# Feed-forward input product as seven half-depth block products, with the h tiles kept in DRAM

### Which function is being tuned?

```python
D_MODEL, D_FF, FF_K, DEPTH = 1024, 2816, 3, 2
...
def conv_ffn(x, buf, w_in, conv_w, w_out):
    h = x @ w_in
    gate, up = h[..., :D_FF], h[..., D_FF:]
    gate, buf_new = causal_dwconv(gate, conv_w, buf)
    return (jax.nn.silu(gate) * up) @ w_out, buf_new
...
        x = layer_norm(ALPHA * x + y, ln_mix_g[i], ln_mix_b[i])
        y, ffb = conv_ffn(x, ff_buf[i], w_ff_in[i], ffconv_w[i], w_ff_out[i])
        ffs.append(ffb)
        x = layer_norm(ALPHA * x + y, ln_ff_g[i], ln_ff_b[i])
```

### What does the change do?

In 19 of the 22 gate/up pairs of each layer, the pair is one product of a 2 x 2 block weight matrix (gate and up by two halves of the depth) with a 2 x 2 block x (two depth halves by two column halves of 546). It is computed as seven block products of four depth steps, each in two column sets of 274 and 272. Four differences of x blocks are formed once per layer, in place in z, after z has been stored to DRAM; four sums of weight blocks are formed for each pair. Some of the products are accumulated in the same PSUM bank, others are joined by VectorE and ScalarE into the gate and up tiles. The first three pairs stay as they were. Each h tile is stored to DRAM; the output products come behind all the pairs, when the h tiles are loaded and split and z is reloaded. The scale ALPHA on the residual is applied with the first output sum. Some semaphores of the other parts are merged.

```diff
--- before.py
+++ after.py
...
+    CHUNK = SPL * KD
+    HQ, HALFT = KD // 2, TW // 2
+    PLAIN = 3
+    NPR = FT - PLAIN
+    OPS = 7
+    TAKE = 274
+    BLOCK = HQ * P
...
+    A11, S2, S3, S1, A12, S4, A22 = range(OPS)
+    BANK = (0, 1, 3, 2, 0, 2, 3)
+    SETS = [(slice(0, TAKE), slice(HALFT, HALFT + TAKE)), (slice(TAKE, HALFT), slice(HALFT + TAKE, TW))]
...
+            t1hi, t1lo, t2hi, t2lo = (sb(c, n, [P, HQ, HALFT], F32R)[:, :, :] for n in ("t1hi", "t1lo", "t2hi", "t2lo"))
         hhi = sb(mem, "hhi", [P, 2, CT, TW], F32R)
         hlo = sb(mem, "hlo", [P, 2, CT, TW], F32R)
...
+        z11, z12 = m.z[:, 0:HQ, 0:HALFT], m.z[:, 0:HQ, HALFT:TW]
+        z21, z22 = m.z[:, HQ:KD, 0:HALFT], m.z[:, HQ:KD, HALFT:TW]
+        t3hi, t3lo = m.zr[:, 0:HQ, 0:HALFT], m.zr[:, 0:HQ, HALFT:TW]
+        t4hi, t4lo = m.xhi[:, 0:HQ, HALFT:TW], m.xlo[:, 0:HQ, HALFT:TW]
+        s1, s2, s3 = (m.z[:, HQ + n, HALFT:HALFT + BLOCK] for n in range(3))
+        wh, wl = (a[:, :, :].rearrange("p k c -> p (k c)") for a in (m.whi, m.wlo))
+        def operand(n):
+            k = slice((n + 4) % 8 * BLOCK, ((n + 4) % 8 + 1) * BLOCK)
+            return wh[:, k], wl[:, k]
+        def source(i, j):
+            gate, up = (m.wraw[:, nth[kind, PLAIN + i] % RAW, :] for kind in ("gate", "up"))
+            return {A11: gate[:, 0:BLOCK], A12: gate[:, BLOCK:UNIT], A22: up[:, BLOCK:UNIT],
+                    S1: s1, S2: s2, S3: s3, S4: s2}[j]
...
+            def store_x(q):
+                sp.wait_ge(s("z_done"), KD * (q + 1))
+                sp.dma_start(d["residual"].rearrange("p (k t) -> p k t", k=KD)[:, :, SPLIT[q]], m.z[:, :, SPLIT[q]])\
+                  .then_inc(s("z_out"), 16)
...
+            def load_hidden(t):
+                c = t // CT
+                stored_hidden(t)
+                if t < 2 * CT:
+                    sp.wait_ge(s("prod"), products(NPR - 1, 1, S1))
+                elif c < 6:
+                    sp.wait_ge(s("prod"), products(NPR - 1, 1, A22))
+                elif c < NCH - 2:
+                    sp.wait_ge(s("out_full"), CHUNK * (c - 3))
+                else:
+                    sp.wait_ge(s("out_full"), CHUNK * (c - NCH + 3))
+                if t >= 4:
+                    sp.wait_ge(s("h_hi"), t - 3)
+                sp.dma_start(hidden(t)[1].bitcast(F32), d["hidden"][t]).then_inc(s(f"h_in{t % 4}"), 16)
+            def reload(n, rows):
+                sp.dma_start(m.z[:, rows, :], d["residual"].rearrange("p (k t) -> p k t", k=KD)[:, rows, :])\
+                  .then_inc(s(f"z_in{n}"), 16)
...
+            def operand_low(i, j):
+                hi, lo = operand(OPS * i + j)
+                pool.wait_ge(s("op_hi"), OPS * i + j + 1)
+                pool.tensor_tensor(lo, source(i, j), hi.bitcast(F32), ALU.subtract).then_inc(s("op_lo"), 1)
...
+            MOVING = [
+                ((m.xhi, m.xlo), 0, 0), ((t2hi, t2lo), 0, None), ((t3hi, t3lo), 0, None), ((t1hi, t1lo), 0, None),
+                ((m.xhi, m.xlo), HQ, 0), ((m.xhi, m.xlo), HQ, 1), ((t4hi, t4lo), 0, None)]
+            def moving(j, e, k):
+                (hi, lo), k0, half = MOVING[j]
+                n = SETS[e][half or 0]
+                return hi[:, k0 + k, n], lo[:, k0 + k, n]
...
+                if j == A12:
+                    pe.wait_ge(s("kept"), kept_first(i, e))
+                if j == S4:
+                    pe.wait_ge(s("joined"), joined(i, e, 3))
+                if j == A22:
+                    pe.wait_ge(s("joined"), joined(i, e, 2))
+            def block_product(i, e, j):
+                if e == 0:
+                    pe.wait_ge(s("op_lo"), OPS * i + j + 1)
+                if i == 0 and e == 0 and j in (S1, S2, S3):
+                    pe.wait_ge(s("t_lo"), {S1: 1, S2: 2, S3: 3}[j])
+                if i == 0 and e == 0 and j == A22:
+                    pe.wait_ge(s("t4_lo"), 1)
+                bank_free(i, e, j)
+                hi, lo = operand(OPS * i + j)
+                out = m.ps[:, 4 * e + BANK[j], 0:size(e)]
+                for k in range(HQ):
+                    c = slice(k * P, (k + 1) * P)
+                    xh, xl = moving(j, e, k)
+                    first = k == 0 and j < A12
+                    pe.matmul(out, hi[:, c], xh, start=first, stop=False, skip_group_check=True)
+                    pe.matmul(out, hi[:, c], xl, start=False, stop=False, skip_group_check=True)
+                    ins = pe.matmul(out, lo[:, c], xh, start=False, stop=k == HQ - 1, skip_group_check=True)
+                ins.then_inc(s("prod"), 1)
...
+            def outs(c):
+                pe.wait_ge(s("w_lo"), split_count(("out", CT * c + 1)))
+                pe.wait_ge(s("h_lo"), CT * (c + 1))
+                for n in range(CHUNK):
                     o, q = n // SPL, n % SPL
-                    seq = SPL * KD * c + n
-                    if seq == 0:
-
-                        pe.wait_ge(s("centred"), HALF * SPL)
-                    if seq == 1:
-
-                        pe.wait_ge(s("ln"), SPL)
-                    if seq >= 2:
-
-                        pe.wait_ge(s("out_free"), seq - 1)
-                    group(m.ps[:, 6 + seq % 2, 0:NS], q, o, (c,))
+                    seq = CHUNK * c + n
+                    if seq >= RING:
+                        pe.wait_ge(s("out_free"), seq - RING + 1)
+                    elif seq in (0, 4):
+                        pe.wait_ge(s("kept"), kept_first(NPR - 1, seq // 4) + 1)
+                    elif seq in (1, 5):
+                        pe.wait_ge(s("joined"), joined(NPR - 1, seq // 4, 1))
+                    elif seq == 2:
+                        pe.wait_ge(s("joined"), joined(NPR - 1, 0, 4))
+                    else:
+                        pe.wait_ge(s("joined"), joined(NPR - 1, 0, 5))
+                    group(m.ps[:, seq % RING, 0:NS], q, o, (c,))
...
+            for i in range(NPR):
+                for e in range(2):
+                    for j in range(OPS):
+                        block_product(i, e, j)
+            for c in range(NCH - 2):
+                outs(c)
...
+            def operand_high(i, j):
+                n = OPS * i + j
+                if j in (A11, A12):
+                    r = nth["gate", PLAIN + i]
+                    act.wait_ge(s(f"w_raw{r % RAW}"), arrivals(r))
+                elif j == A22:
+                    r = nth["up", PLAIN + i]
+                    act.wait_ge(s(f"w_raw{r % RAW}"), arrivals(r))
+                else:
+                    act.wait_ge(s("sums"), 4 * i + {S1: 1, S2: 2, S3: 3, S4: 4}[j])
+                if n >= 8:
+                    act.wait_ge(s("prod"), products((n - 8) // OPS, 1, (n - 8) % OPS))
+                elif n < 4:
+                    act.wait_ge(s("full"), SPL * KD)
+                elif n < 6:
+                    act.wait_ge(s("full0"), SPL * PLAIN)
+                else:
+                    act.wait_ge(s("full1"), SPL * PLAIN)
+                act.copy(operand(n)[0], source(i, j)).then_inc(s("op_hi"), 1)
...
+            def first_kept(i, e):
+                act.wait_ge(s("prod"), products(i, e, A11))
+                if 2 * i + e >= 1:
+                    act.wait_ge(s("joined"), joined(i, e, 1) - 5)
+                act.copy(acc[:, 0:size(e)], m.ps[:, 4 * e, 0:size(e)]).then_inc(s("kept"), 1)
+            def c11(i, e):
+                act.wait_ge(s("prod"), products(i, e, A12))
+                if e == 0:
+                    act.wait_ge(s("conv"), 3 * (PLAIN + i))
+                    act.wait_ge(s("st_done"), PLAIN + i)
+                n = SETS[e][0]
+                act.copy(gb[:, GAP + n.start:GAP + n.stop], m.ps[:, 4 * e, 0:size(e)]).then_inc(s("kept"), 1)
+            def hidden_high(t):
+                act.wait_ge(s(f"h_in{t % 4}"), 16 * (t // 4 + 1))
+                hi, lo = hidden(t)
+                act.copy(hi, lo.bitcast(F32)).then_inc(s("h_hi"), 1)
...
             def low_half(t):
-                c, k = t // CT, t % CT
+                hi, lo = hidden(t)
                 dve.wait_ge(s("h_hi"), t + 1)
-                dve.tensor_tensor(hlo[:, c % 2, k, :], cv[:, :], hhi[:, c % 2, k, :].bitcast(F32), ALU.subtract)\
-                   .then_inc(s("h_lo"), 1)
+                dve.tensor_tensor(lo, lo.bitcast(F32), hi.bitcast(F32), ALU.subtract).then_inc(s("h_lo"), 1)
...
+            def differences():
+                dve.wait_ge(s("z_out"), 16 * SPL)
+                dve.tensor_tensor(z11, z12, z11, ALU.subtract).then_inc(s("diff"), 1)
+                dve.wait_ge(s("diff"), 1)
+                dve.tensor_tensor(z12, z22, z12, ALU.subtract).then_inc(s("diff"), 1)
+                dve.wait_ge(s("diff"), 2)
+                dve.tensor_tensor(z22, z22, z11, ALU.subtract).then_inc(s("diff"), 1)
+                dve.wait_ge(s("diff"), 3)
+                dve.tensor_tensor(z21, z21, z22, ALU.subtract).then_inc(s("diff"), 1)
...
+            def weight_sums(i):
```

(287 more changed lines are left out.)

240 lines of the change are left out of this document (157 added, 83 removed).

### What does the profiler show before the change?

How to read it: one execution, slowest core, us unless ns; L and a number is a source line. 1 busy time by engine, 2 the same in 40 slices (tenths; PEclk the granted TensorE clock), 3 DMA queues, 4 the chain that set the end, 5 groups by cost and what they waited for, 6 DMA issues and landing times. The chain is left out here.

```text
span 3089.9 us, 51969 instructions
## 1 busy us (share of the span) xinstructions
PE 2988.4 (97%) x22320; PEld 2864.1 (93%) x22320; DVE 1610.2 (52%) x2734; ACT 676.4 (22%) x1258; POOL 1114.2 (36%) x748
## 2 busy tenths in 40 slices
PE   8999999999999999999999969999999999999996
PEld 7999668999999999998999968888999999999996
DVE  2338664753344344378676546665563444443356
ACT  2213573211001010023311223333120001101112
POOL 2333101252322223326632227888452322322230
PEclk9999999999999999999999989999999999999998
DMA  6120102011111111113332234332311111111111
GB/s 175 43 66 7 49 1 86 14 55 41 42 48 41 42 42 41 54 37 102 104 93 92 71 98 108 84 84 67 114 37 42 50 47 42 41 48 42 41 39 68
DMA packets 265146, 185.42 MB, mean 60 GB/s; under 512 B 49833, under 2 KB 249879, under 8 KB 264919
## 3 DMA queue, kind: packets, MB, share of 16 engines
q1 hardware_dynamic: 264919, 182.11, 20.5%
HBM read 148.24 MB, written 33.84 MB: 59 GB/s over the span
## 5 line engine op out<-in xcount | busy, mean ns | idle before, releaser
L160 PE MATMUL ps<-xhi,whi 128*128 128x364 f32 (+1 forms) x3504 | 1159.8, 331 | 6.0 <-PEq L922 3.6
L161 PE MATMUL ps<-xlo,whi 128*128 128x364 f32 (+1 forms) x3504 | 1154.2, 329 | 0.0
L166 PE MATMUL ps<-xhi,wlo 128*128 128x364 f32 (+1 forms) x3504 | 1153.2, 329 | 0.0
L160 PEld LDWEIGHTS ps<-xhi,whi 128*128 128x128 f32 (+1 forms) x3504 | 658.8, 188 | 11.6 <-issue 5.9
L161 PEld LDWEIGHTS ps<-xlo,whi 128*128 128x128 f32 (+1 forms) x3504 | 659.1, 188 | 3.2 <-issue 0.3
L166 PEld LDWEIGHTS ps<-xhi,wlo 128*128 128x128 f32 (+1 forms) x3504 | 658.5, 188 | 1.4
L1433 POOL TENSOR_SCALAR whi<-wraw 128x1024 fp32r<-128x1024 f32 x164 | 185.7, 1132 | 1235.6 <-PE ps L166 1235.3
L2005 DVE TENSOR_TENSOR z<-ps,z 128x364 f32<-128x364 f32 x432 | 231.9, 537 | 575.4 <-PE ps L166 575.4
L1436 POOL TENSOR_TENSOR wlo<-wraw,whi 128x1024 fp32r<-128x1024 f32 x164 | 422.0, 2573 | 13.7
L160 PE MATMUL ps<-eo_hhi,whi 128*128 128x364 f32 x528 | 174.5, 331 | 0.0
L160 PE MATMUL ps<-oo_hhi,whi 128*128 128x364 f32 x528 | 174.3, 330 | 0.0
(11 more groups left out here) (419 smaller groups left out, 4235.7 us busy)
## 6 DMA issues: line engine op xcount, KB each, us to landing
wraw<-in_w_ff_in SPq DMA_DIRECT2D x88, 512.0 KB, 4.0
wraw<-in_w_ff_out SPq DMA_DIRECT2D x44, 512.0 KB, 3.3
qkvz<-eo_ob SPq DMA_DIRECT2D x32, 546.0 KB, 4.6
wraw<-in_w_in_o SPq DMA_DIRECT2D x32, 512.0 KB, 4.5
z<-residual SPq DMA_DIRECT2D x6, 1456.0 KB, 9.5
wraw<-in_w_in_e SPq DMA_DIRECT2D x17, 512.0 KB, 4.0
residual<-z SPq DMA_DIRECT2D x3, 1456.0 KB, 6.6
dn_gb<-gates SPq DMA_DIRECT2D x34, 128.0 KB, 3.8
```

Source lines behind the costliest of these rows:

```text
L160: one = pe.matmul(out, whi, xhi, start=start, stop=False)
L161: two = pe.matmul(out, whi, xlo, start=False, stop=False)
L166: return pe.matmul(out, wlo, xhi, start=False, stop=stop)
```

### How long did it take before?

| what | value |
|---|---|
| median of 3 runs | 3088.89 us (3088.61 to 3089.43) |
| span of the profiled execution, first to last instruction | 3089.9 us |
| TensorE matmuls busy | 2988.4 us, 97% |
| TensorE weight loads busy | 2864.1 us, 93% |
| VectorE busy | 1610.2 us, 52% |
| GpSimd busy | 1114.2 us, 36% |
| ScalarE busy | 676.4 us, 22% |
| mean granted TensorE clock | 0.987 of full speed |

### What was predicted before the run?

The prediction took TensorE to bound both feed-forward stages, by the number of matmuls and their period. Its terms summed as 3089 - 110 + 22 = 3001 us, between 2978 and 3035.

### What happened to the run time?

Faster: a run takes 1.6% less time than it did.

The changed kernel takes 3039.4 us (median of 4 runs, 3038.02 to 3041.0) against 3088.97 us before (median of 4 runs): ratio 0.9841, 95% interval 0.9827 to 0.9855, 49.6 us faster. The forecast was 3001 us, 88 us faster, with a range up to 3035 us: right in direction, too large in size, and the time lies above the range.

A forecast was written before the change was run, and what follows sets the result against it.

The forecast's parts named there:

- 110 us saved: Gate/up pairs of both layers: each takes 21.0 us instead of 23.9, 2.9 us less, so 38 pairs save 110 us.
- 22 us given back: Where the pairs end and the products start: uncovered loads and the start of the products, 11 us per layer, 22 in all.
- That TensorE bounds the pairs and the other engines fit in: Feed-forward pairs: TensorE is the bound; per 21 us pair GpSimd needs some 9 us and VectorE 15 us.
- 125 ns for a matmul of 273 columns: Block products: 0.45 ns a column and some 2 ns fixed give 125 ns a matmul, 168 matmuls and 21.0 us a pair.
- That neither weight loads nor waits for freed banks hold the period: Block products: weight loads should not bound the matmul period; three 128-column matmuls with 128x128 weights start 107 ns apart.
- A period near 145 ns: Strongest way to a slower kernel: weight loads or bank waits make a pair 24.4 us, the whole 3130 us; slower 0.06.
- 11 us given back in each layer: End of the pairs: loading 3.3 MB takes 20 us, half uncovered; with the start of the products 11 us per layer.

### Why was the prediction wrong in size and right in direction?

The change made the kernel 49.6 us faster, and the forecast was 88 us. It is faster because 38 gate/up pairs now take 21.3 us of TensorE's time instead of 23.9, which saves 98 us; some 48 us of that are given back around the pairs. The forecast had 110 us saved and 22 us given back, so 26 of the 38 us that are missing lie in what is given back, and 12 in the pairs.

The main cause of the shortfall is that TensorE stops three times in each layer around the block pairs: 17.3 us of waits, and 5.3 us more because the granted clock falls to half behind each of them. With two orders in the queues changed (a weight split put ahead of other work of GpSimd, and two h loads ahead of a store), and nothing else, the kernel took 3008.8 us, 80 us less than before.

- **That TensorE bounds the pairs and the other engines fit in: right.** It is busy 100.00 of 100 us from 700 to 800 us, with VectorE at 58.59 us and GpSimd at 41.84 us.
- **125 ns for a matmul of 273 columns, from matmuls of 364 and 512: nearly right.** They start 126.4 ns apart. A pair takes 21.3 us, where 21.0 was forecast, and took 23.9 us; 38 pairs save 98 us, where 110 was forecast. With eleven instead of nineteen pairs in each layer the kernel took 36.7 us longer, 2.3 us for each of the 16 pairs, while what is given back in layer 1 came out 2 us smaller there.
- **That neither weight loads nor waits for freed banks hold the period: right in the pairs.** A period near 145 ns, the danger that the forecast named, did not come.
- **11 us given back in each layer: this step failed.** It was 24 us (49 - 25). The forecast sized this term by bytes: two h tiles and half of the residual, loaded where the pairs end, at the 9.5 us that one residual load of 1.456 MB had taken, which made 20 us, half of them uncovered. That time of one load was no rate, as other loads were under way beside it (together they moved up to 400 GB/s): here the whole half of the residual, 2.184 MB, landed in 9.9 us. And TensorE waited there for the two h tiles alone. So that wait is the small one, 3.1 us, and 1.5 us at half clock. Not counted were two waits that come from the order of work in a queue:
  - Ahead of the block products, 6.9 us and 2.2 us at half clock. GpSimd splits the weights of the last plain gate tile, and the low parts of two differences of x blocks stand ahead of that in its queue. With this weight split put first, the wait went and the kernel took 3027.5 us, 11.9 us less than 3039.4; three short waits of 3.9 us in layer 1 came in its place.
  - Some 24 us behind the pairs, 6.7 us and 1.6 us at half clock. The load of the third h tile stands behind the store of the last one, which needs the whole chain of the last pair; VectorE stands at that h tile and frees no PSUM bank. With the loads of the third and fourth h tile issued ahead of that store the kernel took 3018.9 us, 20.5 us less, and in layer 1 this wait was gone with the same bytes moved.
- **No term for the clock: missed.** The forecast priced a wait at its length. The matmuls at a granted clock of 0.50 behind the three waits cost 2.2, 1.5 and 1.6 us, a quarter to a half of what the wait itself cost.

With both orders changed the two gains nearly add (30.6 us for 11.9 + 20.5). What is left between 3008.8 us and the 2991 us that the saved matmul time alone would give is 18 us, 9 in each layer. The waits in layer 1 are 8.3 us there (3.2 us at the end of the pairs and four of 1.0 to 1.6 us), and the matmuls at half clock behind the longest of them cost some 1.5 us more; between the marks of layer 1, 9.6 us are missing from the 49.

### What carries over to other kernels?

A change that removes work from the bounding engine is worth its steady part only if the new fixed work around it fits into the queues: follow each in-order queue (the helper engines and the one that issues transfers) through the first and the last step, and ask which item that TensorE needs next stands behind one that it does not need yet. A volume divided by a rate would not have shown either of the two large waits here; moving the calls for two low parts and one pair of loads took away 31 us of the 48 us that had been given back. A wait of TensorE is also to be priced with the half clock that may follow it: here 1.5 to 2.2 us behind waits of 3.1 to 6.9 us.

### What did the runs show of the hardware?

**VectorE and GpSimd held each other up.** In the changed kernel a VectorE subtraction of two SBUF operands (128 x 2184) took 6.61 us from 643.26, and the same shape took 2.43 us next. A GpSimd subtraction of 4.68 us had begun at 642.89, so it ended at 647.57; from there to the end of VectorE's at 649.87 are 2.30 us, about one undisturbed run. A one-input multiplication of 128 x 1092 on VectorE took 4.50 us at 652.74, beside GpSimd's 4.64 us from 652.00, where it took 0.79 us at 677.08, just ahead of GpSimd's next operation at 677.15. The other way round, with both queue orders changed, a VectorE subtraction was under way from 647.01 to 651.54 us, and the GpSimd subtraction that began at 649.21 took 6.67 us instead of 4.68. The Trainium skill, page "SBUF — State Buffer", section "Who interferes with whom", says that a VectorE instruction with two SBUF inputs contends with a GpSimd instruction that reads SBUF, that one in a two-port mode does so too, and that the one that starts first holds the shared ports for the whole instruction; the trace agrees, with 6.61 for 2.43 us. Without this contention the difference would have been done some 4 us earlier, more than half of the wait of 6.9 us; that was read from the trace and not tried alone. The last wait does not hang on it: the VectorE product ahead of the last store took 3.06 us in layer 1, beside GpSimd, and 1.28 us in layer 2, and a wait of 6.3 us stood in layer 2 as well.

**The granted clock fell around three pauses of TensorE, and not around a shorter one.** Behind pauses of 6.93 and 6.66 us it read 0.50 (1.2 GHz) from the first matmul on, for some 16 and 12 matmuls. Behind the pause of 3.08 us the first two matmuls still ran at 1.00, and the next 11 at 0.50. With both queue orders changed, eight matmuls ran at 1.00 behind the pause of 3.19 us at the same place before the clock fell. With eleven block pairs the pause of 2.43 us ahead of them was followed by a granted clock of 1.00 and matmuls at full rate.

**The period of these matmuls goes with their columns.** At a granted clock of 1.00 they start 126.4 ns apart at 272 and 274 columns, 166 ns at 364 and, in the kernel before, 233 ns at 512: about 0.45 ns a column and 2 to 4 ns beside, with weights of 128 x 128 loaded for every one of them.
